# SiLU and y placed ahead of waiting high parts, and sub-block strips placed behind each chunk, in a mixture-of-experts layer

## The diff under test

In items with a sub-block ScalarE does SiLU of a group before the next high part (in plain items for the first group alone), and both output copies of the 128 rows before the high part of chunk `CH + 3`. The strips are made after each chunk's products, and their count in `sub_made` is by chunk, as is the wait of the transfers. The two banks of the sub-block's down sums change places. Before the first item the transfers wait for `x_low` and no longer for `x2_turned`, and VectorE counts the sub-blocks earlier.

```diff
-    sub_made = S("sub_products_made", 6, credit=3)
+    sub_made = S("sub_products_made", CH, credit=5)
...
-        y2_sums = acc[0][1], a_ps[:, 1, :]
+        y2_sums = a_ps[:, 1, :], acc[0][1]
...
-                sp.wait_ge(sub_made.sem, sub_made.at(before, 0) + both * ((ch - RAW) // 2 + 1))
+                sp.wait_ge(sub_made.sem, sub_made.at(before, 0) + both * (ch - RAW + 1))
...
-            sp.wait_ge(x2_turned.sem, x2_turned.at(0, 1))
+            sp.wait_ge(x_low.sem, x_low.at(0, 0))
...
-            def sub_gate_up(i, g):
-
-                if g == 0:
+            def sub_gate_up(i, ch):
+
+                g, half = GROUP_OF[ch], HALF_OF[ch]
+                if ch == 0:
                     pe.wait_ge(x2_turned.sem, x2_turned.at(i, 1))
-                if g < 2:
+                if half == 0 and g < 2:
                     pe.wait_ge(sub_acts.sem, sub_acts.at(i, 0))
                     pe.wait_ge(y2_read.sem, y2_read.at(i, 0))
-                else:
+                elif half == 0:
                     pe.wait_ge(sub_acts.sem, sub_acts.at(i, 5 * (g - 1)))
                 out = acc[g % 2][1]
-                for q in range(4):
+                for q in range(4 if half == 0 else 0):
                     pe.matmul(out[strip(q), 0:P], sel_sub, bias_sub[:, g * 512 + q * P:g * 512 + (q + 1) * P], start=True, stop=False)
-                for n in range(KT):
-                    w = raw[(2 * g + n // 4) % RAW]
+                w = raw[ch % RAW]
+                for n in range(4 * half, 4 * half + 4):
                     for q in range(4):
                         last = pe.matmul(out[strip(q), 0:P], x2T[:, n, :], w[:, n % 4, q * P:(q + 1) * P],
                                          start=False, stop=n == KT - 1)
                 last.then_inc(sub_made.sem, 1)
 
-            def sub_down(i, half):
-
-                pe.wait_ge(sub_acts.sem, sub_acts.at(i, 20 if half else 13))
-                for s in range(2):
-                    w, out = raw[(8 + 2 * half + s) % RAW], y2_sums[s]
-                    for n in range(4 * half, 4 * half + 4):
-                        for q in range(4):
-                            last = pe.matmul(out[strip(q), 0:P], a2T[:, n, :], w[:, n % 4, q * P:(q + 1) * P],
-                                             start=n == 0, stop=n == KT - 1)
+            def sub_down(i, ch):
+
+                s, half = GROUP_OF[ch] - 4, HALF_OF[ch]
+                pe.wait_ge(sub_acts.sem, sub_acts.at(i, 20 if half else (10, 13)[s]))
+                w, out = raw[ch % RAW], y2_sums[s]
+                for n in range(4 * half, 4 * half + 4):
+                    for q in range(4):
+                        last = pe.matmul(out[strip(q), 0:P], a2T[:, n, :], w[:, n % 4, q * P:(q + 1) * P],
+                                         start=n == 0, stop=n == KT - 1)
                 last.then_inc(sub_made.sem, 1)
 
             def item(i, blocks):
                 pe.wait_ge(x_low.sem, x_low.at(i, 0))
                 pe.wait_ge(sel_ready.sem, sel_ready.at(i, 1))
-                for ch in range(8):
+                for ch in range(CH):
+                    if ch == 8:
+                        pe.wait_ge(a_low.sem, a_low.at(i, 2))
+                    if ch == 9:
+                        turn_next(i)
                     products(i, ch)
-                    if ch % 2 == 1:
-                        if ch >= 3:
-                            turn_act(i, (ch - 3) // 2)
-                        if blocks == 2:
-                            sub_gate_up(i, ch // 2)
-                pe.wait_ge(a_low.sem, a_low.at(i, 2))
-                products(i, 8)
-                turn_next(i)
-                products(i, 9)
-                turn_act(i, 3)
-                if blocks == 2:
-                    sub_down(i, 0)
-                products(i, 10)
-                products(i, 11)
-                if blocks == 2:
-                    sub_down(i, 1)
+                    if ch >= 3 and ch < 10 and ch % 2 == 1:
+                        turn_act(i, (ch - 3) // 2)
+                    if blocks == 2 and ch < 8:
+                        sub_gate_up(i, ch)
+                    elif blocks == 2:
+                        sub_down(i, ch)
 
...
             def item(i, blocks):
                 high(i, HIGHS - 1)
                 for g in range(4):
-                    high(i, 2 * g + HIGHS)
-                    silu(i, g)
+                    if blocks == 2 or g == 0:
+                        silu(i, g)
+                        high(i, 2 * g + HIGHS)
+                    else:
+                        high(i, 2 * g + HIGHS)
+                        silu(i, g)
                     high(i, 2 * g + HIGHS + 1)
                     if g < 3:
                         high_act(i, g)
...
                 act.wait_ge(parts_used.sem, parts_used.at(i, 10))
                 pick(i + 1)
                 high(i, CH + 2)
-                high(i, CH + 3)
+                if blocks == 1:
+                    high(i, CH + 3)
                 out(i, 0)
                 out(i, 1)
+                if blocks == 2:
+                    high(i, CH + 3)
                 high(i, CH + 4)
...
-                dve.wait_ge(sub_made.sem, sub_made.at(before, -2))
+                dve.wait_ge(sub_made.sem, sub_made.at(before, -4))
...
-                dve.wait_ge(sub_made.sem, sub_made.at(before, g + 1))
+                dve.wait_ge(sub_made.sem, sub_made.at(before, 2 * g + 2))
...
-                dve.wait_ge(sub_made.sem, sub_made.at(before, 6))
+                dve.wait_ge(sub_made.sem, sub_made.at(before, CH))
...
-            low(0, 0)
-            dve.wait_ge(x_high.sem, x_high.at(0, 0))
-            rest_x()
             dve.memset(subs[:, 0:1], 0)
             dve.tensor_copy(kinds[:, :], k.items[:, 2 * ITEMS:3 * ITEMS]).then_inc(k.list_made, 1)
-            last_gates(dve, k, y[:, 512:512 + TOP_K * N_EXPERTS].rearrange("p (a b) -> p a b", b=N_EXPERTS))
...
             dve.tensor_copy(subs[:, 1:], run[:, :]).then_inc(k.list_made, 1)
+            low(0, 0)
+            dve.wait_ge(x_high.sem, x_high.at(0, 0))
+            rest_x()
+            last_gates(dve, k, y[:, 512:512 + TOP_K * N_EXPERTS].rearrange("p (a b) -> p a b", b=N_EXPERTS))
```

## What the kernel has to compute

```python
def expert_block(args):
    tok, e = args
    xb = u[tok]
    gu = xb @ w_gu[e] + b_gu[e]                 # 1024 x 2048
    gate = jnp.minimum(gu[:, :D_FF], SWIGLU_LIMIT)
    up = jnp.clip(gu[:, D_FF:], -SWIGLU_LIMIT, SWIGLU_LIMIT)
    act = (up + 1) * gate * jax.nn.sigmoid(SWIGLU_ALPHA * gate)
    return act @ w_down[e] + b_down[e]          # 1024 x 1024
...
out = out.reshape(p_rows, -1) * buf_g[:, None]
return jnp.zeros_like(u).at[buf_tok].add(out)
```

## Where the time went without the edit

| what | value |
|---|---|
| time, median of 3 runs | 2322.46 us (2319.85 to 2322.68) |
| profiled execution, its own time | 2315.5 us |
| span of its profile | 2313.8 us |
| TensorE (PE) busy | 2143.6 us, 93% |
| VectorE (DVE) busy | 1735.9 us, 75% |
| ScalarE (ACT) busy | 1383.9 us, 60% |
| transfers, mean over the span | 250 GB/s |
| weight transfers that waited for strips in 1845 to 1915 us | 38.6 us for `sub_gate_up`, 21.3 us for `sub_down` |
| plain and sub-block row additions to `h_dram` (L2189) | 47 |

### One profiled run, no edit

How to read it: one execution, slowest core, us unless ns; L and a number is a source line. 1 busy time by engine, 2 the same in 40 slices (tenths; PEclk the granted TensorE clock), 3 DMA queues, 4 the chain that set the end, 5 groups by cost and what they waited for, 6 DMA issues and landing times. The chain is left out here.

```text
span 2313.8 us, 41865 instructions
## 1 busy us (share of the span) xinstructions
PE 2143.6 (93%) x13448; PEld 1744.3 (75%) x13449; DVE 1735.9 (75%) x2138; ACT 1383.9 (60%) x1617; POOL 514.5 (22%) x579
## 2 busy tenths in 40 slices
PE   8999999988787899989989998889999889999998
PEld 7987877767566678778767776678888667888884
DVE  5436676877665589779769766579999658999997
ACT  4335565544444468657557555457777447778775
POOL 0000000022331132313312312123333113233231
PEclk9999999999788999999999999999999999999996
DMA  4110112149575599879779776589998559999997
GB/s 164 33 54 25 56 51 80 49 158 162 165 276 209 198 364 375 307 273 374 278 270 381 295 273 237 203 310 371 387 371 334 221 203 363 375 377 372 380 362 280
DMA packets 115476, 579.43 MB, mean 250 GB/s; under 512 B 23367, under 2 KB 34816, under 8 KB 55898
## 3 DMA queue, kind: packets, MB, share of 16 engines
q1 hardware_dynamic: 92618, 540.33, 61.7%
q0 software_dynamic: 22800, 38.33, 6.7%
HBM read 551.26 MB, written 38.98 MB: 255 GB/s over the span
## 5 line engine op out<-in xcount | busy, mean ns | idle before, releaser
L2339 ACT ACTIVATE wh<-raw 128x2048 fp32r<-128x2048 f32 x461 | 874.5, 1913 | 442.1 <-DMA raw<-in_w_experts 424.2
L2424 DVE TENSOR_TENSOR wl<-raw,wh 128x2048 fp32r<-128x2048 f32 x459 | 1038.5, 2283 | 42.7 <-PE sums L2261 18.3
L2259 PE MATMUL sums<-wh,xl 128*128 128x512 f32 x1216 | 482.4, 397 | 4.5 <-DVE wl L2424 4.5
L2260 PE MATMUL sums<-wl,xh 128*128 128x512 f32 x1216 | 481.9, 396 | 0.0
L2261 PE MATMUL sums<-wh,xh 128*128 128x512 f32 x1216 | 481.5, 396 | 0.0
L2189 POOL DMA_INDIRECT h_dram<-y,pairs_mine x47 | 126.2, 2686 | 790.4 <-ACT y L2371 787.6
L2259 PEld LDWEIGHTS sums<-wh,xl 128*128 128x128 f32 x1216 | 234.2, 193 | 51.0 <-DVE wl L2424 4.9
L2260 PEld LDWEIGHTS sums<-wl,xh 128*128 128x128 f32 x1216 | 233.3, 192 | 50.8
L2261 PEld LDWEIGHTS sums<-wh,xh 128*128 128x128 f32 x1216 | 232.6, 191 | 50.4
L2259 PE MATMUL sums<-wh,al 128*128 128x512 f32 x608 | 249.7, 411 | 0.0
L2453 DVE SCALAR_TENSOR_TENSOR av<-uc,tg 128x256 f32<-128x256 f32 x152 | 64.6, 425 | 239.6 <-issue 186.1
(11 more groups left out here) (385 smaller groups left out, 3306.0 us busy)
## 6 DMA issues: line engine op xcount, KB each, us to landing
raw<-in_w_experts SPq DMA_DIRECT2D x462, 1024.0 KB
raw<-in_w_chan SPq DMA_DIRECT2D x20, 512.0 KB, 3.4
o_gate<-in_x SPq DMA_DIRECT2D x8, 512.0 KB, 5.4
raw<-in_w_out SPq DMA_DIRECT2D x8, 512.0 KB, 4.4
ht<-in_x SPq DMA_DIRECT2D x8, 512.0 KB
h_dram<-ht SPq DMA_DIRECT2D x8, 512.0 KB
u_dram<-ut SPq DMA_DIRECT2D x8, 512.0 KB
h_all<-h_dram SPq DMA_DIRECT2D x8, 512.0 KB, 6.5
```

The costliest lines, as they stand in the source:

```text
L2259: pe.matmul(out, lo[:, n, :], w_hi[:, kk, :], start=g >= 4 and n == 0, stop=False)
L2260: pe.matmul(out, hi[:, n, :], w_lo[:, kk, :], start=False, stop=False)
L2339: nc.scalar.activation(wh[ch % HIGHS][:, :, :], raw[ch % RAW][:, :, :], ACT.Copy).then_inc(h_split.sem, 1)
L2424: dve.tensor_tensor(wl[ch % LOWS][:, :, :], raw[ch % RAW][:, :, :], wh[ch % HIGHS][:, :, :], ALU.subtract).then_inc(l_split.sem, 1)
```

## Forecast, written ahead of the run

TensorE was taken as the bound left: an item with a sub-block goes from 66 to 52 us (48 of work, 4 of hand-overs). Nine times 14 us is 126, taken as 120, giving 2202 us, between 2165 and 2245.

## Timing with the edit

Change in run time: -2.8%.

| what | before | after |
|---|---|---|
| time, median of 3 runs | 2322.46 us | 2259.52 us (2252.79 to 2260.61) |
| ratio, with 95% interval | 1 | 0.9724 (0.9693 to 0.9755) |
| profiled execution, its own time | 2315.5 us | 2252.79 us |
| span of its profile | 2313.8 us | 2251.1 us |
| TensorE busy | 2143.6 us, 93% | 2132.8 us, 95% |

What follows compares the result with a forecast made beforehand.

Steps and rivals of the forecast that it cites:

- a loop of waits: In items with a sub-block: transfer, ScalarE's high part, SiLU, VectorE's product and TensorE's strips wait in turn; cutting it saves 14 us.
- 14 us an item: Gain in each of nine items with a sub-block, 66 to 52 us; 126 us in all, taken as 120.
- the item after: An item with a sub-block after the change: 48 us of TensorE's work plus 4 us of hand-overs, 52 us.
- floor of 48 us: TensorE's work in an item with a sub-block: 35 us of a plain item, 11.6 us of strips, some 1 us of biases.
- 4 us of hand-overs: Allowance for hand-overs that remain in an item with a sub-block after the change, on top of 48 us.
- the item before: An item with a sub-block before the change, taken as about 66 us from the stretch that holds the last one.
- Two cuts of one loop: SiLU runs before the waiting high part, and each chunk's strips free their own buffer at once; together 14 us an item.
- The forecast's way to end slower: SiLU holds ScalarE, high parts come late, TensorE starves about 1 us in each of 36 groups: about 2358 us; slower 0.04.

## Review

### Why the prediction was right in direction and wrong in size

The kernel became faster by 63 us because a loop of waits in the nine items with a 32-row sub-block was cut. In that loop a weight transfer waited for the sub-block's strips on TensorE, ScalarE waited for that transfer with SiLU behind it, and TensorE waited for what SiLU feeds before it could make the next strips. TensorE stood 10.7 us in each such item before and 5.1 us after, and the item went from 63.6 to 58.0 us: 50.5 us of the 62.7 us between the two profiles. Moving SiLU alone ahead of the waiting high part, beside the new start, took the item to 55.0 us and the kernel to 2235.4 us, while the new start alone left the item at 63.9 us. That part of the prediction, the mechanism and the direction, holds: no engine was busy throughout, and the waits could be cut.

The size failed: 2202 us was predicted, with 2165 to 2245, and 2259.5 us was measured. The forecast was 14 us an item (66 before, 52 after), and it was 5.6 (63.6 and 58.0). The step that failed is the item after: a floor of 48 us of TensorE's work and 4 us of hand-overs, the waits between engines that remain. Of the 8.4 us that were missing, 3.7 are the floor, 2.3 the hand-overs, and 2.4 the item before, which was read from the last one's stretch and not from all nine.

- **The floor of 48 us was too low.** It added 35 us of a plain item, 11.6 us of strips and 1 us of biases. A plain item measured 35.8 us. With the strips behind each pair and the full clock TensorE's work in an item with a sub-block is 49.7 us, so the strips and biases cost 13.9 us. Behind each chunk it is 51.7 us, since TensorE goes from products to strips and back twelve times and not six. So before the change an item held 10.7 us of waits and, as an estimate, 3.3 us of lost clock (53.0 us of work less 49.7), 13.9 us in all (63.6 less 49.7), and a forecast of 14 us asked for every bit of both. With the strips by chunk only 63.6 less 51.7, 11.9 us, could be had, 107 us in nine items. Taking three of four tiles out of the strips lowered the work from 52.9 to 45.6 us and the time to 2208.2 us, so TensorE's own work is indeed the larger part of what is left.
- **The 4 us of hand-overs were 6.3, for a wait that the prediction did not see.** They were 5.1 us of waits and 1.2 us of lost clock (52.9 less 51.7). The strips of group 2 now come a chunk earlier, right behind the first chunk of their group, and they were still told to wait for the turned product of group 0. That product stands on VectorE behind the next group's steps, which wait for ScalarE's copy of the turned act, which stands behind a high part that waits for a transfer. TensorE stood 2.69 us for it in the last such item and 18.7 us in the stretch from 1100 to 2250 us; in the kernel before it did not stand for it at all. With the strips waiting only until their bank was read and SiLU done, all else as in the change, the item took 53.9 us and the kernel 2217.3 us (ratio 0.9543, 0.9506 to 0.9581), 42 us less. This wait is the main reason that the change brought about half of what was forecast.
- **Two cuts of one loop were given one gain, without asking what each does.** Each is enough. SiLU ahead of the waiting high part, with the strips left behind each pair, gave 2235.4 us; the strips behind each chunk, with ScalarE's old order, gave 2250.8 us; both together gave 2259.5 us. What moved y ahead adds nothing that shows (2243.1 us with it, 2235.4 us without). The prediction gave the strips' new place no cost, since it adds no arithmetic; it costs the 2 us of going back and forth and the new wait.
- **The start had no term.** The transfers' first wait is moved too, and the weights of the first items came earlier: the first item with a sub-block began 14.8 us earlier in the profile. That start alone made 2314.2 us, ratio 0.9983 (0.9962 to 1.0005), so its share of the time is under 9 us and isn't settled.
- **The forecast's way to end slower, SiLU holding ScalarE so long that high parts come late, did not come about.** ScalarE does stand in front of SiLU for the gate, up to 2.88 us at a time in the last such item, but TensorE does not wait for the parts behind it: its waits in the stretch from 1100 to 2250 us name the turned products, the act's product and other small ones, and no high or low part.

### What to carry to other kernels

Bound the gain of a cut wait by the idle time of the engine that must do the work, over all items of the kind (10.7 us here, and some 3 us of clock lost behind the waits), before summing durations into a floor of one's own. Where a loop of waits is closed through several engines, one cut can be enough, as here: try the cheapest alone, since a second may only add its price. When work is moved earlier, look at every wait that it carries along: one that asked for more than it needed cost nothing at the old place and 42 us at the new one.

### What the runs showed of the hardware

A short wait on TensorE can cost more than its own length. After the 2.69 us of idle time the products of the next chunk began 0.43 us apart (1816.92 and 1817.35 us) in place of 0.23 us, and the stretch from 1815 to 1820 us had a granted clock of 0.66, so part of it ran at 1.2 and not 2.4 GHz. It need not: with ScalarE's new order and the strips by pair TensorE stood idle for 2.64 us, and the item's window of 54.2 us kept a granted clock of 1.00. The Trainium skill, "TensorE: Matmul & The Clock Gate", section "What's actually happening", names these two rates, the half one for an idle engine and the full one for a busy one. The trace agrees on the two levels, with 0.43 against 0.23 us; which of two nearly equal waits brings the lower one is not told by these runs.

Taking TensorE from fp32r products to 32-column fp32 strips and back costs, as an estimate, about a third of a microsecond each time: six more such turns made 2 us more work in an item at the full clock (51.68 against 49.68 us; 51.39 us in two items of the run in which the strips waited only until their bank was read and SiLU done).
